# Query slots alternated with gate slots, and two more raw buffers, in a two-layer decoder trunk on eight cores

## What was changed

The last eight gate slots and the eight query slots alternate: gate 8, query 0, gate 9, query 1 and so on. Query slots get the PSUM banks 4 and 5 for their products and 6 and 7 for the squares, with a semaphore of their own, `q_taken`. The rotation and the turns of the first half of the queries move with them, the turns of `cq`, the latents and the rotary key move to the slots of gate chunk 1, and `cq` is turned first. The first two keys, which use banks 4 and 5, wait for the last queries to be taken. Two further raw buffers lie over tiles 0 to 7 of `x_hi` and hold the slots `cq` 2 and 3; the later loads thereby move to other raw buffers. The core of the diff:

```diff
-STAGES = [("ckv", KT // 2, 2 * CKV), ("cq", SPC, SLOT), ("gate", CHUNKS * SPC, SLOT), ("q", PAIRS, LT * QCOLS),
+GATES_ALONE = CHUNKS * SPC - PAIRS
+STAGES = [("ckv", KT // 2, 2 * CKV), ("cq", SPC, SLOT), ("gate", GATES_ALONE, SLOT), ("gate_q", 2 * PAIRS, SLOT),
...
+def gate_slot(n):
+    return FIRST["gate"] + n if n < GATES_ALONE else FIRST["gate_q"] + 2 * (n - GATES_ALONE)
+
+def query_slot(i):
+    return FIRST["gate_q"] + 2 * i + 1
...
+X_RAW = ROOT_RAW + 1
+EARLY.update({FIRST["cq"] + 2: X_RAW, FIRST["cq"] + 3: X_RAW + 1})
+LENT_UNTIL = {FIRST["aout"] + 25: (OWN_RAW, QUERY_RAW, ROOT_RAW), FIRST["kv"]: (X_RAW, X_RAW + 1)}
...
-GATE_TURNS = {(1, SPC - 1): (0, 1), (2, 0): (2, 3), (2, 1): (LT,), (2, 2): (LT + 1,)}
-GATE_TURNS_TAKEN = {(2, 0): (0, 1), (2, 1): (2, 3), (2, 2): (LT,), (2, 3): (LT + 1,)}
-QUERY_TURNS_AFTER = {PAIRS // 2: 0, PAIRS - 1: 1}
+GATE_TURNS = {(1, 0): (0,), (1, 1): (1, 2), (1, 2): (3, 4), (1, 3): (5,)}
+GATE_TURNS_TAKEN = {(1, 1): (0,), (1, 2): (1, 2), (1, 3): (3, 4), (2, 0): (5,)}
+QUERY_TURNS_AFTER = {PAIRS // 2: 0, PAIRS - 2: 1}
...
-for _name, _n in [("c", LT), ("kr", 1), ("cq", 1), ("q", 2 * GROUPS), ("att", HEADS + GROUPS)]:
+for _name, _n in [("cq", 1), ("c", LT), ("kr", 1), ("q", 2 * GROUPS), ("att", HEADS + GROUPS)]:
...
+            [("x_hi_raw", [P, 2, SLOT], F32)],
...
+        Q_BANK, Q_IDLE_BANK = 4, 6
...
+                if first in (X_RAW, X_RAW + 1):
+                    sp.wait_ge(weights_used, X_HEAD * (first - X_RAW + 1) // 2)
+                    sp.wait_ge(own_copied, first - X_RAW + 1)
...
             def turn_queries(half, part):
-                pe.wait_ge(dense_taken, DENSE["q"] + (half + 1) * PAIRS // 2)
+                pe.wait_ge(q_taken, (half + 1) * PAIRS // 2)
...
+            def queries(i):
+                s = query_slot(i)
+                if i == 0:
+                    wait_turn(pe, TURN["cq"])
+                    pe.wait_ge(c_squared, TT)
+                    pe.wait_ge(dense_taken, 1)
+                if i >= 2:
+                    pe.wait_ge(q_taken, i - 1)
                 pe.wait_ge(weights_split, s + 1)
                 for n in range(LT):
                     w = slice(n * QCOLS, (n + 1) * QCOLS)
-                    mm = three(banks[0:TOK, d % 2, 0:QCOLS], (cqT_hi[:, n, :], cqT_lo[:, n, :]),
+                    mm = three(banks[0:TOK, Q_BANK + i % 2, 0:QCOLS], (cqT_hi[:, n, :], cqT_lo[:, n, :]),
                                (w_hi[:, s % RING, w], w_lo[:, s % RING, w]), n == 0, n == LT - 1)
                 mm.then_inc(weights_used, 1)
                 if i in QUERY_TURNS_AFTER:
                     turn_queries(0, QUERY_TURNS_AFTER[i])
+            for j in range(CHUNKS):
+                open_dense(DENSE["gate"] + j)
+                for q in range(SPC):
+                    dense_slot("gate", j, q, DENSE["gate"] + j, (xo_hi, xo_lo), TOK)
+                    for n in GATE_TURNS.get((j, q), ()):
+                        turn_latents(n)
+                    if j * SPC + q >= GATES_ALONE:
+                        queries(j * SPC + q - GATES_ALONE)
...
             def keys(h):
+                if h < 2:
+                    pe.wait_ge(q_taken, PAIRS - 1 + h)
+                    wait_turn(pe, TURN["kr"] - 1)
+                    wait_turn(pe, TURN["kr"])
...
# ScalarE
             for j in range(CHUNKS):
...
                 for q in range(SPC):
+                    i = j * SPC + q - GATES_ALONE
...
+                    if i >= 1:
+                        take_queries(i - 1)
+                        if i - 1 in QUERY_TURNS_AFTER:
+                            round_queries(0, QUERY_TURNS_AFTER[i - 1])
                     prefetch(slot_of("gate", j, q) + RING - 1)
+                    if i >= 0:
+                        prefetch(query_slot(i) + RING - 1)
...
-            for i in range(PAIRS):
-                if i == 0:
-                    take_gate(CHUNKS - 1)
-                else:
-                    take_queries(i - 1)
-                if i - 1 in QUERY_TURNS_AFTER:
-                    round_queries(0, QUERY_TURNS_AFTER[i - 1])
-                prefetch(FIRST["q"] + i + RING - 1)
             take_queries(PAIRS - 1)
-            round_queries(0, QUERY_TURNS_AFTER[PAIRS - 1])
+            take_gate(CHUNKS - 1)
...
# VectorE
+                    i = j * SPC + q - GATES_ALONE
+                    if i - 1 in QUERY_TURNS_AFTER:
+                        rest_of_queries(0, QUERY_TURNS_AFTER[i - 1])
                     prefetch(slot_of("gate", j, q) + RING - 1)
+                    if i >= 0:
+                        prefetch(query_slot(i) + RING - 1)
+                    if i == PAIRS // 2 + 1:
+                        rotate_queries(0)
...
-            for i in range(PAIRS):
-                if i - 1 in QUERY_TURNS_AFTER:
-                    rest_of_queries(0, QUERY_TURNS_AFTER[i - 1])
-                prefetch(FIRST["q"] + i + RING - 1)
-                if i == PAIRS // 2 + 1:
-                    rotate_queries(0)
-            rest_of_queries(0, QUERY_TURNS_AFTER[PAIRS - 1])
             rotate_queries(1)
```

More of the change, by code:

```diff
@@ L84 @@
 SLOTS = len(WIDTH)
+def gate_slot(n):
+    return FIRST["gate"] + n if n < GATES_ALONE else FIRST["gate_q"] + 2 * (n - GATES_ALONE)
+def query_slot(i):
+    return FIRST["gate_q"] + 2 * i + 1
+for _i in range(PAIRS):
+    STAGE_OF[gate_slot(GATES_ALONE + _i)], STAGE_OF[query_slot(_i)] = "gate", "q"
+    WIDTH[query_slot(_i)] = LT * QCOLS
 LATENT, KEYS, OWN_RAW, QUERY_RAW, ROOT_RAW = RAW, RAW + 2, RAW + 4, RAW + 5, RAW + 6
@@ L90 @@
                                                 (10, ROOT_RAW))})
-LENT, LENT_UNTIL = (OWN_RAW, QUERY_RAW, ROOT_RAW), FIRST["aout"] + 25
-FRONT_RAW, FRONTS = ROOT_RAW + 1, 4
+X_RAW = ROOT_RAW + 1
+EARLY.update({FIRST["cq"] + 2: X_RAW, FIRST["cq"] + 3: X_RAW + 1})
+LENT_UNTIL = {FIRST["aout"] + 25: (OWN_RAW, QUERY_RAW, ROOT_RAW), FIRST["kv"]: (X_RAW, X_RAW + 1)}
+FRONT_RAW, FRONTS = X_RAW + 2, 4
 RAW_BUFFER, RAW_LOADS, RAW_BEFORE, _last = [], [], [], {}
 for _s in range(SLOTS):
-    if _s == LENT_UNTIL:
-        _last = {b: s for b, s in _last.items() if b not in LENT}
+    _last = {b: s for b, s in _last.items() if b not in LENT_UNTIL.get(_s, ())}
     if _s in EARLY:
@@ L130 @@
 _d = 0
-for _name, _n in [("cq", 1), ("gate", CHUNKS), ("q", PAIRS), ("e0", CHUNKS), ("aout", CHUNKS), ("ple0", CHUNKS),
+for _name, _n in [("cq", 1), ("gate", CHUNKS), ("e0", CHUNKS), ("aout", CHUNKS), ("ple0", CHUNKS),
                   ("conv", KINDS * CHUNKS), ("e1", CHUNKS), ("bout", CHUNKS), ("ple1", CHUNKS)]:
@@ L184 @@
     _next[_item[0]] += 1
-for _c, _stage in [(1, "cq")] + [(CHUNKS, "gate")]:
-    SLOT_AT.update({((_stage, c), q): FIRST[_stage] + c * SPC + q for c in range(_c) for q in range(SPC)})
+SLOT_AT.update({(("cq", 0), q): FIRST["cq"] + q for q in range(SPC)})
+SLOT_AT.update({(("gate", c), q): gate_slot(c * SPC + q) for c in range(CHUNKS) for q in range(SPC)})
 SOURCE = {s: item[1] * SPC + q for (item, q), s in SLOT_AT.items()}
+SOURCE.update({query_slot(i): i for i in range(PAIRS)})
 EMBED_BEFORE = {("bout", 0): 1}
@@ L377, in build @@
         var_ready, root_ready, vector_step = sems("var_ready", "root_ready", "vector_step")
-        kr_ready, cq_normed, q_roped = sems("kr_ready", "cq_normed", "q_roped")
+        kr_ready, cq_normed, q_roped, q_taken = sems("kr_ready", "cq_normed", "q_roped", "q_taken")
         e_done, dense_taken = sems("e_done", "dense_taken")
@@ L425, in raw_slot @@
                 return B["ckv_raw"][:, b - FRONT_RAW, 0:w]
+            if b >= X_RAW:
+                return B["x_hi_raw"][:, b - X_RAW, 0:w]
             return (O["own_raw"], B["query_raw"], B["root_raw"])[b - OWN_RAW][:, 0:w]
@@ L503, in _ @@
                     continue
-                src = A["w_" + STAGE_OF[s]][SOURCE.get(s, s - FIRST[STAGE_OF[s]])]
+                src = A["w_" + STAGE_OF[s]][SOURCE[s] if s in SOURCE else s - FIRST[STAGE_OF[s]]]
                 sp.dma_start(raw_slot(s), src).then_inc(raw_loaded[RAW_BUFFER[s]], 16)
@@ L638, in turn_latents @@
                     for t in range(TT):
+                        m = n - TURN["c"]
                         src = kr_rot[:, t, :, :].rearrange("p a f -> p (a f)") if n == TURN["kr"] else \
-                            c_nat[:, t, n * P:(n + 1) * P]
+                            c_nat[:, t, m * P:(m + 1) * P]
                         mm = pe.transpose(banks[:, turn_bank(n), t * P:(t + 1) * P], src, ident[:])
                 mm.then_inc(turned, 1)
[L644 to L649, removed]
             def turn_queries(half, part):
-                pe.wait_ge(dense_taken, DENSE["q"] + (half + 1) * PAIRS // 2)
+                pe.wait_ge(q_taken, (half + 1) * PAIRS // 2)
                 if part:
@@ L663, in turn_queries @@
                     mm.then_inc(turned, 1)
-            wait_turn(pe, TURN["cq"] - 1)
-            wait_turn(pe, TURN["cq"])
-            for i in range(PAIRS):
-                d, s = DENSE["q"] + i, FIRST["q"] + i
```

(91 more changed lines are left out.)

## The computation

```python
def mla_mixer(u, w_in, q_norm_g, kv_norm_g, w_q_up, w_kv_up, qn_g, kn_g, w_out, cos, sin):
    z = u @ w_in
    c_q, c_kv, k_rope, gate = jnp.split(z, [512, 1024, 1088], axis=-1)
    q = (rmsnorm(c_q, q_norm_g) @ w_q_up).reshape(bsz, s_len, 16, 192)
    kv = (rmsnorm(c_kv, kv_norm_g) @ w_kv_up).reshape(bsz, s_len, 16, 256)
    k_nope, v = kv[..., :128], kv[..., 128:]
    ...
    q = apply_rope_tail(rmsnorm(q, qn_g), cos, sin)
    k = apply_rope_tail(rmsnorm(k, kn_g), cos, sin)
    o = causal_block_attention(q, k, v).reshape(bsz, s_len, 2048)
    return (jax.nn.silu(gate) * o) @ w_out
```

## Where the time went without the edit

| what | value |
|---|---|
| times of three runs | 674.32, 716.64, 717.24 us |
| profiled execution | 674.71 us, span of its slowest core 672.7 us |
| busy, of the span: TensorE, VectorE, ScalarE | 91%, 79%, 71% |
| mean of one rounding of a raw slot (`w_hi`) on ScalarE | 1853 ns |
| mean of one rest (`w_lo`) on VectorE | 2219 ns |
| traffic | 185.03 MB, mean 275 GB/s |
| granted TensorE clock, slowest core | 0.98 |

### One profiled run, no edit

How to read it: one execution, slowest core, us unless ns; L and a number is a source line. 1 busy time by engine, 2 the same in 40 slices (tenths; PEclk the granted TensorE clock), 3 DMA queues, 4 the chain that set the end, 5 groups by cost and what they waited for, 6 DMA issues and landing times.

```text
span 672.7 us, 8597 instructions; the slowest of 8 cores (668.7 to 672.7 us)
## 1 busy us (share of the span) xinstructions
PE 615.3 (91%) x3364; PEld 454.0 (67%) x3364; DVE 528.1 (79%) x556; ACT 478.7 (71%) x537; POOL 45.9 (7%) x32
## 2 busy tenths in 40 slices
PE   7999999989999999999999997998998968887775
PEld 7999556667888888856655555666666645675554
DVE  3976989795556555598989998889899887888876
ACT  5865888875765555877769758677777667866684
POOL 0000200002100000010003520000000000100000
PEclk8999999997999999999999998999999998899999
DMA  8983899995102146789899999999999999999992
GB/s 241 326 298 132 256 323 339 315 329 221 63 1 76 51 154 230 262 282 339 308 310 332 306 347 314 336 339 344 343 338 328 346 341 342 342 334 333 344 348 89
DMA packets 29364, 185.03 MB, mean 275 GB/s; under 512 B 3275, under 2 KB 4043, under 8 KB 8973
## 3 DMA queue, kind: packets, MB, share of 16 engines
q1 hardware_dynamic: 29037, 184.32, 81.4%
q10 hardware_dynamic: 288, 0.16, 0.1%
HBM read 183.95 MB, written 0.52 MB: 274 GB/s over the span
## 4 chain that ended last, share of the span: by engine, by line
PE 56%; DVE 18%; DMA 14%; ACT 8%; issue 3%; POOL 0%; SPq 0%; ACTq 0%; DVEq 0%
PE banks L550 15%; PE banks L552 14%; PE banks L551 14%; DVE w_lo L1253 14%; DMA w_raw<-in_w_ple 7%; ACT w_hi L940 6%; PE banks L733 4%; DMA latent_raw<-in_w_conv 3%; DMA w_raw<-in_w_bout 3%; PE banks L613 2%; PE banks L614 2%; PE banks L704 2%; DMA ckv_raw<-in_w_ckv 1%; PE banks L875 1%; PE banks L721 1%
## 5 line engine op out<-in xcount | busy, mean ns | idle before, releaser
L1253 DVE TENSOR_TENSOR w_lo<-w_raw,w_hi 128x2048 fp32r<-128x2048 f32 (+2 forms) x108 | 238.1, 2219 | 52.1 <-ACT w_hi L940 51.7
L940 ACT ACTIVATE w_hi<-w_raw 128x2048 fp32r<-128x2048 f32 (+2 forms) x108 | 199.4, 1853 | 60.1 <-PE banks L552 33.8
L613 PE MATMUL banks<-w_hi,u_both 128*128 128x512 f32 x192 | 81.0, 422 | 28.7 <-DVE w_lo L1253 28.2
L614 PE MATMUL banks<-w_lo,u_both 128*128 128x512 f32 x192 | 77.4, 403 | 0.0
L1253 DVE TENSOR_TENSOR w_lo<-latent_raw,w_hi 128x2048 fp32r<-128x2048 f32 x28 | 63.9, 2289 | 9.8 <-ACT w_hi L940 9.6
L613 PEld LDWEIGHTS banks<-w_hi,u_both 128*128 128x128 f32 x192 | 37.3, 194 | 46.7 <-DVE w_lo L1253 25.4
L1253 DVE TENSOR_TENSOR w_lo<-key_raw,w_hi 128x2048 fp32r<-128x2048 f32 x27 | 61.5, 2289 | 5.6 <-ACT w_hi L940 5.4
L940 ACT ACTIVATE w_hi<-key_raw 128x2048 fp32r<-128x2048 f32 x27 | 51.7, 1917 | 18.7 <-PE banks L552 6.3
L940 ACT ACTIVATE w_hi<-latent_raw 128x2048 fp32r<-128x2048 f32 x28 | 53.7, 1916 | 15.8 <-PE banks L552 5.3
L550 PE MATMUL banks<-w_hi,u_hi 128*66 128x512 f32 x128 | 50.8, 397 | 2.3 <-DVE w_lo L1253 2.2
L551 PE MATMUL banks<-w_lo,u_hi 128*66 128x512 f32 x128 | 50.3, 393 | 0.0
(11 more groups left out here) (279 smaller groups left out, 1356.5 us busy)
## 6 DMA issues: line engine op xcount, KB each, us to landing
w_raw<-in_w_conv SPq DMA_DIRECT2D x36, 1024.0 KB, 11.9
w_raw<-in_w_gate SPq DMA_DIRECT2D x16, 1024.0 KB, 8.1
w_raw<-in_w_ple SPq DMA_DIRECT2D x15, 1024.0 KB, 23.1
latent_raw<-in_w_conv SPq DMA_DIRECT2D x14, 1024.0 KB, 11.3
key_raw<-in_w_conv SPq DMA_DIRECT2D x14, 1024.0 KB, 12.3
latent_raw<-in_w_ple SPq DMA_DIRECT2D x8, 1024.0 KB, 16.5
w_raw<-in_w_bout SPq DMA_DIRECT2D x8, 1024.0 KB, 23.0
w_raw<-in_w_aout SPq DMA_DIRECT2D x7, 1024.0 KB, 6.6
```

What stands on the lines that cost most here:

```text
L613: pe.matmul(dst, still[0][:, k, :], mh, start=k == 0, stop=False)
L614: mm = pe.matmul(dst, still[0][:, k, :], ml, start=False, stop=k == KT - 1)
L940: act.activation(w_hi[:, s % RING, 0:WIDTH[s]], raw_slot(s), ACT.Copy).then_inc(weights_hi, 1)
L1253: dve.tensor_tensor(w_lo[:, s % RING, 0:WIDTH[s]], raw_slot(s), f32(w_hi[:, s % RING, 0:WIDTH[s]]), ALU.subtract).then_inc(weights_split, 1)
```

## Measured

The kernel now needs 1.3% more time.

The change made the kernel slower: against the kernel before on the same chips the time is 1.0131 times as long, 95% interval 1.0112 to 1.015, about 9 us. The times are 683.40, 684.36 and 684.48 us, against 674.32, 675.99 and 676.64 us before. In some runs of every kernel the cores of one or both dies showed a lower clock; such runs are left out of all times and ratios here, and such cores are left out of all rows. The profiled execution took 683.4 us, the span of its slowest core was 681.5 us.

The account below looks back on a forecast made before the run. TensorE was taken to bound the gate stage and ScalarE the query stage; mixing them could save 2.6 us plus about 1.5 us, at most 4.1 us. About 3 us was expected: 671 us against 674.71 us, range 665 to 676 us.

Parts of the forecast that it names:

- nearly continuous to the first key: Mixed gate and query slots: TensorE should run with hardly a pause up to the first key product.
- the 1.56 us wait there: End of the query stage: wait for the first key slot's rest while VectorE rotates queries; about 1.5 us can go.
- The rival it named: ScalarE limits the pairs, late takes hold the query banks, first keys wait: 676.5 us; slower by over 2% had chance 0.02.
- The two raw buffers: Loads in this stretch: the buffers alone bring nothing visible, but keep faster slots from starving; no size given.
- The expected gain of about 3 us: Gate and query stages up to the first key: at most 4.1 us can go, about 3 us expected, as ScalarE keeps little slack.
- the query slots' excess on ScalarE: Query stage: a slot costs ScalarE 2.42 us and TensorE 2.1 us; the excess, 8 x 0.32 = 2.6 us, can go.
- at most 4.9 us: Each pair of a gate and a query slot: TensorE 4.9 us, ScalarE 4.3 us, with takes and gaps nearer 4.9.
- VectorE has room there: Rotation of the queries: it lands in the middle of the pairs, where VectorE has room; no size given.
- a shorter idle before the keys: Start of the keys: less idle time before it might give back one or two microseconds.
- the clock at the start of the keys: Start of the keys: this stretch, with its clock at 0.82, stays as it was.

## Review

### Why the prediction was wrong

The forecast was 671 us, 3 to 4 us faster than before. The kernel became about 9 us slower.

**Main cause: a load that waits for the last gate slot, and the loads behind it.** The buffer of the first key slot lies over the operand that all gate products read, so its load waits for the last gate slot. Alternating the slots moved that gate slot from eight query slots before the keys to one. On core 0 the load went out at 139.3 us instead of 124.3 us, and the next four key and value loads stood behind it in SyncE's order. From 125 to 145 us the DMA share of the slowest core fell from 0.98 to 0.16, and TensorE stood idle 9.05 us before the first key. With this buffer given to the sixth key/value slot, and the alternation kept, the kernel took 670.1 to 672.6 us, 0.9959 times the kernel before. With the late wait alone put into the kernel before, that kernel became slower by 0.83%.

**The step that failed** is the claim that TensorE would be nearly continuous to the first key, with about 1.5 us of the 1.56 us wait there gone. The forecast looked at what each slot costs on each engine and at the waits that existed, and took it that loads would be there because roundings had not waited for loads. It did not ask what the load of the key slot itself waits for. The sum therefore has no term for it. What was missing is about 8.3 us (median first key at 149.5 us, against 141.2 us with the buffer moved and all else kept), more than all terms of the sum together.

**The rival it named was another one.** The strongest way to a loss was that ScalarE would limit the pairs and late takes would hold the banks, at 676.5 us. In the changed kernel ScalarE was busy 10.03 of 20.00 us from 125 to 145 us, so it was starved and not the limit. With the late load removed it was busy 16.31 us, and the first key product started 0.17 us after the last query product, so no late emptying of the query banks held the keys back either.

**The two raw buffers** were said to bring nothing by themselves, and to keep faster slots from starving. The first half held: the alternated kernels with and without them were at 0.9959 and 0.9955. The second half was not borne out. With them the first key load went out at 119.97 us (core 4) instead of 125.12 us (core 0), and the first key product stood at 140.9 us on both.

**The expected gain of about 3 us** came, at 0.4 to 0.5%, once the late load was removed, but little of it where the sum placed it; that the size fits is in part luck. The sum had 2.6 us from the query slots' excess on ScalarE and 1.5 us from the wait before the keys, at most 4.1 us by the first key. Only 0.8 to 1.0 us appeared there (medians 141.2 and 141.0 us, with and without the new raw buffers, against 142.0 us). Core 4 shows why. Before the change:

```profile
100.00:125.00 25.00, 25.00 (x122) 15.89 (x120) 20.91 (x17) 20.02 (x25) 0.00 (x0) 1.00 1.00 338
125.00:145.00 20.00, 16.87 (x104) 12.40 (x102) 17.24 (x18) 17.56 (x45) 0.00 (x0) 1.00 0.99 325
```

With the slots alternated and the buffer moved:

```profile
100.00:125.00 25.00, 24.29 (x124) 15.75 (x123) 19.69 (x10) 21.58 (x38) 0.00 (x0) 1.00 0.95 313
125.00:145.00 20.00, 18.38 (x100) 12.94 (x99) 18.27 (x20) 16.31 (x29) 0.00 (x0) 1.00 0.80 264
```

(Columns: stretch, length, busy time of TensorE, its weight loads, VectorE, ScalarE and GpSimd, clock, DMA share, GB/s.) Before, TensorE was idle only 3.1 us from 100 to 145 us, the wait before the keys included, so 4.1 us could not be saved there: the sum added that wait to an excess for all eight query slots, while TensorE was not idle at all until 125 us. And 2.3 us of idle time stayed, since the pairs had waits of their own: TensorE waited for VectorE's rest of a slot 2.1 us in four waits, up to 0.9 us each. A pair took 5.35 us from one query slot's rounding to the next one's (the mean of seven on this core) and not at most 4.9 us. The longest of these waits was 0.86 us, and it follows the rotation of the queries: VectorE rotated from 131.12 to 133.77 us, while a slot lay rounded from 131.84 us on. The forecast had said that VectorE has room there; before the change the wait in this place was 0.89 us.

By the last value load the gain was 1.4 to 1.8 us (with and without the new raw buffers). The clock from 140 to 165 us was 0.90 against 0.85, and 5% of that stretch is about 1.2 us, an estimate. The forecast had named one or two microseconds from a shorter idle before the keys as possible; that the clock accounts for the rest of the gain is argued and was not isolated, and about 1 us came later still and was not traced.

**The clock in the lossy case** went the other way. The forecast let the clock at the start of the keys stay or gain; from 145 to 164.5 us it was 0.70 instead of 0.82. After the 9.05 us of idling the products of 512 columns started 0.43 us apart instead of 0.23 us, which is the lower level (1.2 GHz), until 155.90 us:

```profile
150.44 0.77 PE banks L574
151.21 0.43 PE banks L575
151.63 0.43 PE banks L576
```

These are pieces of the chain of waits of the changed kernel: start, length, what. The page "TensorE: Matmul & The Clock Gate" of the Trainium skill, section "Wait — 56ns, not 53.3ns?", gives 426.7 ns between the starts of such products at 1.2 GHz and 215.7 ns at 2.4 GHz; the trace agrees with the first, and its 0.23 us is some 7% above the second. The kernel before has a fall of the clock in this place too, on core 0 from about 151 to 157.5 us, so only the difference counts. The lower clock fits that the delay grew from 7.5 us at the first key to 8.9 us at the last value load; this was not isolated.

### What to carry to other kernels

When slots are reordered, list every wait that names one of them, on all engines and above all on the one that issues loads: a wait such as "the last gate slot is used" keeps its text and changes its time. A buffer that lies over another operand should go to a load that is due after that operand's last use; here the sixth key/value slot took it at no cost. Since loads are issued in order, a blocked load early in the list also holds those behind it, here four. That no engine waited for loads before a change says nothing of the loads whose issue the change itself moves. An idle time that the profile puts down to "issue" is resolved by following the engines that feed it, down to the queue. And before slots are mixed to fill an engine's idle time, read how much idle time there is in that stretch: it bounds the gain, here 3.1 us where the sum had 4.1 us.

### What the runs showed of the hardware

A gap on TensorE can cost more than its length. In the kernel before, with the late wait alone, the first key was 3.8 us late, the last value load 5.5 us and the end 0.83%, about 5.6 us; the granted clock from 140 to 165 us was 0.76 on the mean of the cores instead of 0.85. In the kernels without that wait the clock of this same stretch still varied between cores of one execution, from 0.86 to 1.00 in the alternated kernel without the new buffers, and with it the last value load, from 173.21 us on the core at 1.00 to about 176.6 us on those at 0.86. In the kernel before with the buffer moved it varied more: all first keys started between 141.2 and 142.2 us, the two cores at 1.00 issued the last value load at 173.7 and 173.9 us, and the three at 0.80 at 178.8 to 179.3 us.
